# One encoder kernel: the norm between stages moved into the stage before it, a narrower router product, and three of eight filter chunks moved to TensorE four taps at a time

### What is the reference?

```python
for l in range(2):
    h = rms_norm(x, norm1_w[l]) * (1 + sc1) + sh1
    mix = attention_mixer(h, ...) if l == 0 else conformer_conv(h, ...)
    x = x + g1 * mix
    h = rms_norm(x, norm2_w[l]) * (1 + sc2) + sh2
    x = x + g2 * moe_ffn(h, ...)

def conformer_conv(h, ...):
    a = h @ pw1_w + pw1_b
    g = a[..., :1024] * jax.nn.sigmoid(a[..., 1024:])
    y = depthwise_conv(g, dw_w, width=31) + dw_b     # each channel by itself
    y = jax.nn.silu(layer_norm(y, ln_w, ln_b))
    return y @ pw2_w + pw2_b

def moe_ffn(h, ...):
    scores = jax.nn.sigmoid(h @ router_w)            # 64 experts, best 8 of a token
    ...
```

### What does the change do?

The norm ahead of the second, third and fourth stage is done at the end of the stage before: squares by half rows as X is added to, mean, root and scaling row by row, turning into free banks. The router's and the shared expert's weights are loaded at the end of the stage before as well. The router's product runs with the 64 experts as output rows and 256 tokens as columns, even and odd chunks of channels side by side in two halves of the array, and a product with two stacked identities adds the halves and turns them. In the convolution a chunk holds 128 neighbouring channels (pw1's weight columns are then contiguous), and the small vectors come as rows that TensorE turns. VectorE filters chunks 0 to 4 whole, one chunk after the other. TensorE filters chunks 5, 6 and 7, four taps in one product: 32 products with 32 output rows for a chunk, from a buffer with four copies of the chunk, each shifted by one token, which SyncE makes by 16 transfers between partitions for a chunk. VectorE builds the small diagonals in one instruction for a chunk.

```diff
+        half_ss = [small[:, 0:2], small[:, 6:8]]
+        def square_half(act, s, t, h):
+            cols = slice(512 * h, 512 * h + 512)
+            act.activation(XN[:, t, cols], X[:, t, cols], ACT.Square, scale=D ** -0.5,
+                           accum_out=half_ss[h][:, t:t + 1]).then_inc(s["squared"][0], 1)
+        def row_mean(dve, s, t):
+            wait_norm(dve, s, "squared", 2 * t + 2)
+            dve.scalar_tensor_tensor(ms[:, t:t + 1], half_ss[0][:, t:t + 1], EPS, half_ss[1][:, t:t + 1],
+                                     ALU.add, ALU.add).then_inc(s["mean"][0], 1)
+        def row_rstd(pool, s):
+            for t in range(TT):
+                wait_norm(pool, s, "mean", t + 1)
+                pool.tensor_tensor(rstd[:, t:t + 1], ms[:, t:t + 1], eps_half[:, t:t + 1], ALU.pow
+                                   ).then_inc(s["rstd"][0], 1)
+        def scale_row(dve, s, t):
+            wait_norm(dve, s, "rstd", t + 1)
+            dve.tensor_scalar(XN[:, t, :], X[:, t, :], rstd[:, t:t + 1], None, ALU.mult).then_inc(s["xn"][0], 1)
+        def turn_rows(pe, s, first_bank):
+            for t in range(TT):
+                wait_norm(pe, s, "xn", t + 1)
+                for k in range(KC):
+                    last = pe.transpose(banks[first_bank + k // 2][:, (k % 2) * T + t * P:(k % 2) * T + (t + 1) * P],
+                                        XN[:, t, k::KC], ident)
+                    if t == 1 and k % 2:
+                        last.then_inc(s["turned"][0], 1)
...
+                    sp.wait_ge(pv_done, 8)
+                    load_router(sp, 0)
...
+                    for t in range(TT):
+                        for h in range(2):
+                            act.wait_ge(x_added, 2 * t + h + 1)
+                            square_half(act, nx, t, h)
+                    act.wait_ge(ab_step, 6)
+                    modulate_act(act, nx, 0, 1, first_bank=4)
...
-                    dve.wait_ge(mod_in, 32)
-                    affine(dve, mod_chain[0], 0, 1)
-                    affine(dve, mod_chain[0], 1, 0)
...
                                                        ALU.mult))
-                            dve.tensor_tensor(X[:, t, cols], X[:, t, cols], tmp, ALU.add)
+                            dve.tensor_tensor(X[:, t, cols], X[:, t, cols], tmp, ALU.add).then_inc(x_added, 1)
+                        if t == 0:
+                            dve.wait_ge(mod_in, 32)
+                            affine(dve, mod_chain[0], 0, 1)
+                            affine(dve, mod_chain[0], 1, 0)
+                        row_mean(dve, nx, t)
+                        scale_row(dve, nx, t)
+                    modulate_dve(dve, nx, 0, 1, first_bank=4)
...
+                        for t in range(TT):
+                            row_mean(dve, nx, t)
+                        for t in range(TT):
+                            scale_row(dve, nx, t)
+                        modulate_dve(dve, nx, 1, 0)
...
-                    norm_pe(pe, ns)
                     wait_h(pe, ns)
-                    pe.wait_ge(router_in, 32)
-                    for t in range(TT):
-                        for k in range(KC):
-                            last = pe.matmul(banks[4][:, t * E_N:(t + 1) * E_N], hT[:, k, t * P:(t + 1) * P],
-                                             RW[:, k, :], start=(k == 0), stop=(k == KC - 1))
-                    last.then_inc(logits_done, 1)
+                    pe.wait_ge(router_in[l], 32)
+                    for k in range(KC // 2):
+                        for a in range(2):
+                            last = pe.matmul(banks[5][E_N * a:E_N * (a + 1), 0:T], RW[:, 2 * k + a, :],
+                                             hT[:, 2 * k + a, :], start=(k == 0), stop=(k == KC // 2 - 1))
+                    last.then_inc(halves_done, 1)
                     for g in range(4):
+                        if g == 1:
+                            pe.wait_ge(halves_kept, 1)
+                            for t in range(TT):
+                                last = pe.matmul(banks[4][:, t * E_N:(t + 1) * E_N], halves[:, t * P:(t + 1) * P],
+                                                 fold, start=True, stop=True)
+                            last.then_inc(logits_done, 1)
...
             if low:
+                sp.dma_start(conv_rows[0:2, :], pw1_b[0].rearrange("(s n) -> s n", s=2)).then_inc(cvec_in, 16)
+                sp.dma_start(conv_rows[2:2 + CONV_W, :], dw_w[0]).then_inc(cvec_in, 16)
+                for a, src in enumerate((dw_b, conv_ln_w, conv_ln_b)):
+                    sp.dma_start(conv_rows[2 + CONV_W + a:3 + CONV_W + a, :], src).then_inc(cvec_in, 16)
                 sp.dma_start(pw1_low, v[:, PW1_HIGH:KC]).then_inc(pw1_in, 16)
-                sp.dma_start(PW2, pw2_w[0].rearrange("(p k) n -> p k n", k=KC)).then_inc(pw2_in, 16)
+                sp.dma_start(PW2, pw2_w[0].rearrange("(k p) n -> p k n", k=KC)).then_inc(pw2_in, 16)
...
+            PW1_ORDER = [0, 1, 5, 2, 3, 6, 4, 7]
+            PLACE = [PW1_ORDER.index(m) for m in range(KC)]
+            Y_ORDER = [0, 1, 2, 5, 3, 6, 7, 4]
...
+                    def shifted(m):
+                        sp.wait_ge(glu_ready, PLACE[m] + 1)
+                        for q in range(4):
+                            for i in range(4):
+                                sp.dma_start(GS[32 * q:32 * q + 32, m - VEC_CHUNKS, i],
+                                             G[32 * i:32 * i + 32, m, q:q + SW]).then_inc(shift_in[m - VEC_CHUNKS], 16)
+                    sp.wait_ge(pads_clear, 2)
+                    shifted(5)
+                    shifted(6)
                     sp.wait_ge(pw1_done, KC)
+                    shifted(7)
                     units = ada_w[1].rearrange("(p k) n -> p k n", k=KC)[:, :, 2 * ADA_N:3 * ADA_N]
                     for i in range(KC):
                         if i >= UNIT_BUFS:
...
+                    sp.wait_ge(x_added, 2 * TT)
+                    load_router(sp, 1)
...
-                    for m in range(HALF_V):
-                        glu(m)
-                    for m, w in VEC_TAPS:
-                        if (m, w) in GLU_BEFORE:
-                            glu(GLU_BEFORE[m, w])
-                        if w == 0:
-                            dve.wait_ge(glu_ready, m + 1)
-                            ins = dve.tensor_scalar(Y[:, m], G[:, m, 0:T], taps[:, 0, m:m + 1],
-                                                    vec[:, 0, m:m + 1], ALU.mult, ALU.add)
-                        elif w == "sum":
-                            dve.wait_ge(tap_done, taps_done(m, SPLIT - 1))
-                            dve.wait_ge(diag_used, CONV_W - SPLIT)
-                            ins = dve.tensor_tensor(Y[:, m], banks[PE_BANK[m]][:, 0:T], Y[:, m], ALU.add)
-                        else:
-                            dve.wait_ge(tap_done, taps_done(m, w - 1))
-                            ins = dve.scalar_tensor_tensor(Y[:, m], G[:, m, w:w + T], taps[:, w, m:m + 1],
-                                                           Y[:, m], ALU.mult, ALU.add)
-                        ins.then_inc(tap_done, 1)
+                                                 sig[:, k % 2], ALU.add, ALU.mult).then_inc(glu_ready, 1)
+                    def build(c):
+                        dve.tensor_tensor(diag[c].rearrange("p j i c -> p (j i) c"),
+                                          eye.unsqueeze(1).broadcast_to([P, 32, 32]),
+                                          wS[:, c].rearrange("p j i -> p (j i)").unsqueeze(2)
+                                          .broadcast_to([P, 32, 32]), ALU.mult).then_inc(diag_ready, 1)
+                    def filter_taps(m, w0, w1):
+                        for w in range(w0, w1):
+                            if w == 0:
+                                dve.wait_ge(glu_ready, PLACE[m] + 1)
+                                ins = dve.tensor_scalar(Y[:, m], G[:, m, 0:T], taps[:, 0, m:m + 1],
+                                                        vec[:, 0, m:m + 1], ALU.mult, ALU.add)
+                            else:
+                                dve.wait_ge(tap_done, CONV_W * m + w)
+                                ins = dve.scalar_tensor_tensor(Y[:, m], G[:, m, w:w + T], taps[:, w, m:m + 1],
+                                                               Y[:, m], ALU.mult, ALU.add)
+                            ins.then_inc(tap_done, 1)
+                    glu(0)
+                    filter_taps(0, 0, 14)
+                    glu(1)
+                    filter_taps(0, 14, 29)
+                    dve.wait_ge(shift_taps, 17)
+                    build(0)
+                    glu(5)
+                    filter_taps(0, 29, CONV_W)
+                    filter_taps(1, 0, 16)
+                    glu(2)
+                    filter_taps(1, 16, CONV_W)
+                    build(1)
+                    filter_taps(2, 0, 9)
+                    glu(3)
+                    filter_taps(2, 9, 28)
```

(103 more changed lines are left out.)

228 lines of the change are left out of this document (110 added, 118 removed).

### Where does the old version spend its time?

One profiled execution on the slowest core, in us unless ns is written; L12 is line 12 of the kernel. 1 busy time (PEld: TensorE's weight loads), 2 busy tenths in 40 slices (PEclk: granted clock), 3 DMA queues, 4 the chain that ended last, 5 costly groups with the idle time before them and its releaser, 6 DMA issues. The chain is left out here.

```text
span 1472.7 us, 18719 instructions
## 1 busy us (share of the span) xinstructions
PE 1400.7 (95%) x6812; PEld 744.9 (51%) x6812; DVE 544.2 (37%) x1238; ACT 278.8 (19%) x543; POOL 33.3 (2%) x41
## 2 busy tenths in 40 slices
PE   4989979999999999999969997999999999999996
PEld 1445455454544545445449964645454444545443
DVE  1367253233232332323334982422223232332323
ACT  1026220111111111111112451111111111111111
POOL 3020000000000000000010000000000000000000
PEclk9999989999999999999979998899999999999998
DMA  9979864999999999999981317489999999999991
GB/s 359 358 247 325 339 243 175 380 421 421 422 422 422 422 422 422 422 422 422 424 319 44 158 72 271 186 346 394 420 419 410 412 412 421 402 421 408 416 409 47
DMA packets 88160, 510.94 MB, mean 347 GB/s; under 512 B 23736, under 2 KB 25831, under 8 KB 29359
## 3 DMA queue, kind: packets, MB, share of 16 engines
q1 hardware_dynamic: 84191, 507.81, 85.2%
q10 hardware_dynamic: 3552, 2.24, 0.5%
q0 software_dynamic: 368, 0.25, 0.1%
HBM read 507.20 MB, written 3.06 MB: 346 GB/s over the span
## 5 line engine op out<-in xcount | busy, mean ns | idle before, releaser
L1571 PE MATMUL bank<-ring,W 128*64 128x512 f32 x1088 | 239.4, 592 | 1.8 <-issue 1.0
L1609 PE MATMUL bank<-ring,W 128*64 128x512 f32 x1056 | 241.1, 598 | 0.0
L1571 PE MATMUL bank<-ring,hT 128*64 128x512 f32 x1024 | 225.2, 592 | 0.0
L1405 DVE SCALAR_TENSOR_TENSOR split<-bank,W,split 128x512 fp32r<-128x512 f32 x132 | 99.1, 751 | 190.1 <-ACT split L1233 185.5
L1451 PE MATMUL bank<-pick,split 128*128 128x256 f32 x1120 | 166.7, 292 | 0.0
L1379 DVE TENSOR_TENSOR W<-W,bank 128x256 f32<-128x256 f32 x66 | 40.9, 620 | 336.5 <-ACT W L1223 336.5
L1571 PEld LDWEIGHTS bank<-ring,W 128*64 128x64 f32 x1088 | 79.5, 137 | 155.4 <-issue 155.4
L1571 PEld LDWEIGHTS bank<-ring,hT 128*64 128x64 f32 x1024 | 73.6, 137 | 146.2 <-issue 146.2
L1550 PE MATMUL bank<-split,pickT 128*128 128x512 f32 x528 | 140.6, 408 | 3.3 <-DVE split L1405 3.3
L1451 PEld LDWEIGHTS bank<-pick,split 128*128 128x128 f32 x1120 | 142.3, 190 | 1.0 <-issue 1.0
L1233 ACT ACTIVATE split<-bank,W 128x512 fp32r<-128x512 f32 x132 | 90.7, 687 | 244.3 <-PE bank L1609 244.3
(11 more groups left out here) (252 smaller groups left out, 1053.4 us busy)
## 6 DMA issues: line engine op xcount, KB each, us to landing
ring<-in_exp_w_gate SPq DMA_DIRECT2D x132, 1024.0 KB, 10.9
ring<-in_exp_w_up SPq DMA_DIRECT2D x132, 1024.0 KB, 13.0
ring<-in_exp_w_down SPq DMA_DIRECT2D x132, 1024.0 KB, 11.2
ring<-in_ada_w SPq DMA_DIRECT2D x40, 1024.0 KB, 7.6
W<-in_ada_w SPq DMA_DIRECT2D x8, 1024.0 KB, 16.3
ring<-in_pw_w SPq DMA_DIRECT2D x4, 2048.0 KB, 12.6
ring<-in_w_in SPq DMA_DIRECT2D x4, 1952.0 KB, 12.0
ring<-in_w_out SPq DMA_DIRECT2D x1, 4096.0 KB, 16.4
```

Of the source, the lines that this page charges most:

```text
L1405: dve.scalar_tensor_tensor(O_lo[:, cols], banks[6 + h][:, :], gslot[:, 0:1], O_hi[:, cols].bitcast(F32), ALU.mult, ALU.subtract).then_inc( ...
L1571: last = pe.matmul(banks[4][64 * b:64 * b + 64, :], xgT[v][:, k, c0:c0 + 64], gu(slot(2 * u + b), k), start=(k == 0), stop=(k == KC - 1))
L1609: last = pe.matmul(banks[6 + h][64 * b:64 * b + 64, :], UT[:, j, 64 * b:64 * b + 64], down(slot(2 * u + b), j, h), start=(j == 0), stop=(j ...
```

### How long did it take before?

| | before |
|---|---|
| time, median of 3 runs | 1472.3 us (1471.29 to 1472.4) |
| the profiled execution: its own time / its span | 1474.55 us / 1472.7 us |
| busy: PE, PEld, DVE, ACT | 1400.7, 744.9, 544.2, 278.8 us |
| attention's last add to X starts (0.69 us long) / the router's first product of layer 0 starts | 196.06 / 206.43 us |
| layer 0's last adds to X start (2.01 us for two) / pw1 starts | 756.79 / 768.63 us |
| pw1 in all, a chunk every 7.68 us | 768.63 us, 62.97 us long |
| the first gated chunk, VectorE | 782.67 us, 0.48 us long |
| 73 filter taps of TensorE | 831.44 us, 31.69 us long |
| ada_w products 0 to 2 / 3 to 7, TensorE | 867.38, 2.78 us long / 873.75, 4.50 us long |
| pw2 | 878.55 us, 27.70 us long |
| granted clock 775 to 900 us / 745 to 775 and 900 to 930 us | 1.00 / 0.72 |
| the issue of one small load on SyncE's queue | 0.43 us |

### What was expected?

The prediction took TensorE to bound the kernel nearly everywhere. Its terms, -7 for changes of stage, -6 router, +2.5 convolution and +1 clock, gave about -9.5 us: 1462.8 us, range 1455 to 1469.

### Faster or slower?

The edit hardly moved the run time (+0.43%).

| | before | changed |
|---|---|---|
| median of the runs | 1471.8 us (4 runs) | 1478.3 us (4 runs, 1477.1 to 1479.1) |
| ratio | | 1.0043, 95% interval 1.0028 to 1.0058 |
| the profiled execution: its own time / span | 1474.55 / 1472.7 us | 1477.14 / 1475.1 us |
| busy: PE, PEld, DVE, ACT | 1400.7, 744.9, 544.2, 278.8 us | 1375.3, 702.3, 553.7, 256.8 us |

The kernel became 6.5 us slower by the medians, although TensorE has 25 us less work. The two profiled executions are only 2.4 us apart: the one of before took 2.3 us more than the median given ahead, the one of after 1.2 us less than its own. (In 13 executions of the kernel before that were timed later, the time goes with TensorE's mean granted clock: 1468.2 us at 0.980, 1476.3 us at 0.974. The changed kernel's four runs had 0.967 to 0.970.)

A forecast was written before the change was run, and what follows sets the result against it.

The forecast's parts named there:

- Changes of stage: Last add to X until the router's first product, after attention and convolution: 9.8 us would become 6.2, 7 us saved in all.
- Router: Router products of 5.2 and 7.1 us would become about 2.7 and 3.5 with copy and fold, 6 us saved.
- A tap that waits for the one before it: VectorE's convolution filter: taps in a row on one chunk would cost about 0.51 us each instead of 0.40, 155 taking 79 us.
- VectorE's end: Convolution filter on VectorE: starting near 777 with 86 us of work, it would end near 863 against 867.5, a gain not kept.
- the convolution's end comes 2 to 3 us later: Convolution: late last copies delay eight ada_w loads, so pw2 begins at about 881 instead of 878.55; 2.5 us in the sum.
- the right row: Convolution: last gate near 850, shifted copies 7 us to issue, ada_w loads from 857 to near 880, pw2 at about 881.
- pw2's first products would run at a lower clock: Start of pw2 in the convolution: TensorE's longer idle time there may lower its clock, 1 us more as an estimate.
- The strongest way to slower: Convolution: a dependent tap costing 0.60 us instead of 0.51 would move gate, copies, loads and pw2 by some 14 us, to 1476.

### Why was the prediction wrong?

The forecast was 1462.8 us (1455 to 1469), with 86% for faster; measured were 1478.3 us, 0.4% slower than before. Point by point:

- Changes of stage, forecast 7 us saved: right. From the last add to X to the router's first product 5.8 and 6.0 us pass instead of 9.7 and 9.8, 7.7 us saved.
- Router, forecast 6 us saved: 5.4 us measured to the shared product (2.3 and 3.1), in layer 1 with 1.2 us lost to a wait for the shared expert's weights.
- A tap that waits for the one before it was forecast at 0.51 us and took 0.518. Every tap raises a semaphore in both kernels; what differs is the wait, which costs 0.518 us a tap behind the tap just before and 0.40 with two or three chunks in a round. The Trainium skill, "VectorE: DVE Perf Modes", section "The DRAIN you can't avoid", reports eight copies that took the same time with a semaphore after each and after the last alone, and concludes that the semaphore costs nothing extra. No run here tries that; the price seen here belongs to the wait.
- That VectorE's end would come at 863 instead of 867.5 compares two things: 867.49 is where centring starts, and the last tap of before ended at 865.37. The sum does not use it.
- **The step that failed: "the convolution's end comes 2 to 3 us later".** Counted from the product that closes layer 0's experts, pw2 (the convolution's last product) started 16.1 us later than before, 13.6 us more than forecast. The forecast named the right row (gate of the last chunk, its copies, the ada_w loads, pw2), but it put no wait of VectorE into it and no lower clock ahead of pw2:
  - The gate of chunk 7 came 9.3 us later than forecast (106.2 us after that product instead of 96.8). Of that the start of the filter gives about 4 us: pw1 waited 3.4 us for 2 MB of its weights, which landed 14.1 us after their issue where the same load took 7.2 before, and its first chunk took 10.0 us (764.10 to 774.10) at a mean granted clock of 0.67 from 760 to 775 us. VectorE's idle time for the gates of chunks 3 and 7 gives about 5.5 us (2.1 and 3.4). The forecast had none: it names no wait of VectorE for TensorE. But on TensorE the filter products of chunks 5 and 6 wait 9.1 and 8.8 us for their copies, and pw1 of chunks 3 and 7 stands behind them. After these waits TensorE ran at a granted clock of 0.50, and the two products took 5.34 and 6.56 us where one took 3.66 us at 1.00, which by these rows is about 4.6 of the 5.5 us.
  - A copy took 0.63 us of SyncE's queue, not the 0.43 of a small load: 10.0 us for 16 instead of 7, 3.1 us more; from the gate to the first load of ada_w 10.6 us passed instead of 7.
  - From the first ada_w load to pw2 it took 24.7 us, forecast 24.
- That pw2's first products would run at a lower clock, forecast 1 us: they did not, the granted clock is 1.00 from 888 to 917 us, and pw2 took 27.73 us against 27.70. The lower clock came earlier, at the filter products. That pw2 was spared is luck in part: in the kernel with an early gate and taps in a round of two chunks it began at 0.50 and took 29.93 us.
- The strongest way to slower that was named, a tap at 0.60 us, did not happen. The row it would have delayed was late for other reasons.

The main cause of the measured outcome: in the new convolution TensorE, VectorE and SyncE wait for each other in one row. The copies of chunk 7 and 8 MB of loads, which TensorE multiplies ahead of pw2, come behind the gate of chunk 7, and that gate stands behind 131 of VectorE's 155 taps and behind a product of TensorE that waits for copies. With pw1 and the gate of chunk 7 alone moved ahead on both engines, the same instructions took 1464.5 us, 13.8 less than the changed kernel. With the copies of chunk 7 alone left out, pw2 started 9.8 us earlier. With the old convolution and the rest of the change kept, the kernel took 1458.1 us. So the merge and the router gain 14 us and the new convolution loses 20.

The queue's order alone is not the cause: with chunk 7's copies on ScalarE's queue the kernel took 1480.2 us. Nor do VectorE's slow taps carry the loss once the gate is early: with the taps in a round of two chunks on top of it the kernel took 1461.2 us, 3.3 less with intervals that overlap, though VectorE ended 11 us sooner. What faster taps would bring with the gate in its late place was not tried. As 131 taps stand ahead of that gate, their price may well have a part in the loss against the kernel before. It has none in the miss of the forecast, which had it right.

Two things stay open. About 4 us between the medians (6.5 us) and the profiled executions (2.4 us) are placed by no trace. And of the remaining 6 us by which the kernel with the early gate stays behind the kernel with the old convolution, the traces place 4.3, in pw2's start. 1.8 of them are there when centring starts, behind VectorE's last tap. The other 2.4 come behind it: the ada_w products 0 to 2 took 5.18 us instead of 2.78, at a mean granted clock of 0.52, after TensorE had waited 5.0 us for the last tap. No run removes either by itself.

### What carries over to other kernels?

When work moves to an idle engine by way of many small transfers, write down the whole row that the last piece goes through, on every engine in program order, its waits included; an engine with free time can still hold up the others if a product that must wait for a transfer stands ahead of one that need not. Put first on each engine what others wait for (here pw1 of the last chunk on TensorE and its gate on VectorE), and let large loads that need a freed buffer not depend on the last small transfer. And when two changes are made at once, time one of them alone: here a gain of 14 us was hidden under a loss of 20.

### What did the runs show of the hardware?

- A copy of 32 partitions by 284 elements from partition to partition took 0.63 us of SyncE's queue and 0.64 of ScalarE's (median length of the instruction 591 and 612 ns), against 0.43 us for a small load. Alone it landed 1.9 us after its issue; beside eight 1 MB loads 9.0 us.
- Five small loads (124 KB, 8 KB and three of 4 KB, in 36 rows of 4 KB) ahead of a 2 MB load made it land after 14.1 us; behind it, the 2 MB landed after 7.2. The Trainium skill, "DMA: Bandwidth & Descriptors", section "Why a DMA increments its semaphore by 16 and not by 1", says that a transfer runs on the largest number of engines up to 16 that divides its outer sizes, so the 31 rows of the taps would all go over one engine and hold up that engine's share of the large load. The landing times agree with it; no view here shows the engines one by one.
- Contiguous weight columns in pw1 shortened the mean weight load from 337 to 198 ns and a chunk from 7.68 to 6.91 us at full clock (the sigmoids at 774.10, 781.00 and 787.91).
- VectorE: 0.518 us from tap to tap where each waits for the last one, 0.40 in a round of two chunks as well as of three.
- TensorE's granted clock, of which the rows show two levels, 1.00 (2.4 GHz) and 0.50 (1.2 GHz), decides what a product takes: 64 instructions of the four-tap filter 3.66 us at 1.00 (after a wait of 2.3 us for copies) and 6.56 us mostly at 0.50 (after a wait of 8.8); three ada_w products 2.78 and 5.18 us; pw2 27.70 us, and 29.93 when its first 4.5 us ran at 0.50.
